# Folding the pooling branch's group map into the input projection, on the chip

**Trace summary.** How to read it: one execution, slowest core, us unless ns; L and a number is a source line. 1 busy time by engine, 2 the same in 40 slices (tenths; PEclk the granted TensorE clock), 3 DMA queues, 4 the chain that set the end, 5 groups by cost and what they waited for, 6 DMA issues and landing times.

```text
span 2663.2 us, 34297 instructions; the slowest of 8 cores (2647.5 to 2663.2 us)
## 1 busy us (share of the span) xinstructions
PE 2544.0 (96%) x12256; PEld 1168.7 (44%) x12256; DVE 1220.7 (46%) x1364; ACT 887.0 (33%) x1241; POOL 557.5 (21%) x844
## 2 busy tenths in 40 slices
PE   1799999999999999999999999999999999999996
PEld 1344444444444444444444444444444444444442
DVE  0456325562345524564245632565335562446523
ACT  4122532234322343234422344223532234322211
POOL 1122211121112232112111223211211123311211
PEclk9999999999999999999999999999999999999998
DMA  8657764667545685466645587455754558545652
GB/s 171 95 68 121 113 98 69 107 115 139 91 76 101 138 145 86 80 113 149 113 70 95 101 167 125 65 104 103 160 92 74 101 124 155 81 81 109 130 76 98
DMA packets 125590, 286.50 MB, mean 108 GB/s; under 512 B 14064, under 2 KB 14192, under 8 KB 125040
## 3 DMA queue, kind: packets, MB, share of 16 engines
q0 software_dynamic: 97344, 183.02, 47.4%
q1 hardware_dynamic: 28080, 101.29, 12.0%
HBM read 433.67 MB, written 33.55 MB: 175 GB/s over the span
## 4 chain that ended last, share of the span: by engine, by line
PE 88%; DMA 5%; DVE 3%; issue 2%; ACT 2%; SPq 0%; DVEq 0%; POOLq 0%; POOL 0%; ACTq 0%
PE ps_z L465 64%; PE ps_z L482 14%; PE ps_z L656 6%; DMA sb_wsl<-ws 2%; PE ps_z L595 2%; DMA sb_cT<-cT 2%; PE ps_z L664 1%; PE ps_z L407 1%; DMA sb_xt<-x 1%; ACT sb_hT L414 0%; DVE sb_xn L697 0%; DMA y<-sb_xn 0%; DVE sb_t L520 0%; DVE sb_t L523 0%; DVE sb_t L527 0%
## 5 line engine op out<-in xcount | busy, mean ns | idle before, releaser
L465 PE MATMUL ps_z<-sb_hT,sb_wsl 128*128 128x512 bf16 x8192 | 1818.6, 381 | 27.3 <-DMA sb_wsl<-ws 20.5
L465 PEld LDWEIGHTS ps_z<-sb_hT,sb_wsl 128*128 128x128 bf16 x8192 | 803.4, 98 | 1003.8 <-issue 45.7
L255 POOL DMA_DIRECT2D sb_wsl<-ws x640 | 346.0, 541 | 1505.4 <-PE ps_z L465 1128.9
L352 POOL TENSOR_TENSOR sb_nwt<-sb_nwt,sb_mhalf 128x1 f32<-128x1 f32 x128 | 122.2, 957 | 582.8 <-DVE sb_nwt L350 549.5
L482 PE MATMUL ps_z<-sb_yb,sb_wsl 128*128 128x512 bf16 x1024 | 231.5, 379 | 0.0
L482 PE MATMUL ps_z<-sb_ya,sb_wsl 128*128 128x512 bf16 x1024 | 231.4, 379 | 0.0
L618 DVE TENSOR_TENSOR sb_t<-ps_z,sb_t 128x1024 f32<-128x1024 f32 x64 | 78.4, 1225 | 330.3 <-ACT sb_t L616 330.3
L656 PE MATMUL ps_z<-sb_wo,sb_mg 128*128 128x512 bf16 x896 | 201.5, 379 | 0.0
L506 DVE SCALAR_TENSOR_TENSOR sb_v<-ps_z,sb_cvec,sb_t 128x1024 f32<-128x1024 f32 x64 | 82.2, 1284 | 249.0 <-PE ps_z L465 248.9
L616 ACT ACTIVATE sb_t<-ps_z,sb_cvec 128x1024 f32<-128x1024 f32 x64 | 71.3, 1115 | 337.0 <-PE ps_z L465 337.0
L513 ACT ACTIVATE sb_t<-ps_z,sb_cvec 128x1024 f32<-128x1024 f32 x64 | 71.3, 1114 | 325.1 <-PE ps_z L465 325.1
(11 more groups left out here) (75 smaller groups left out, 1516.3 us busy)
## 6 DMA issues: line engine op xcount, KB each, us to landing
sb_wsl<-ws POOLq DMA_DIRECT2D x640, 256.0 KB, 4.1
sb_xn<-x SPq DMA_DIRECT2D x64, 512.0 KB, 6.2
y<-sb_xn SPq DMA_DIRECT2D x64, 512.0 KB, 3.0
sb_xt<-x SPq DMA_DIRECT2D x58, 512.0 KB, 5.4
sb_wo<-wo POOLq DMA_DIRECT2D x32, 256.0 KB, 5.8
sb_t<-x SPq DMA_DIRECT2D x6, 512.0 KB, 36.6
sb_ya<-adaw POOLq DMA_DIRECT2D x1, 2048.0 KB, 22.2
sb_yb<-adaw POOLq DMA_DIRECT2D x1, 2048.0 KB, 35.9
```

Source lines behind the costliest of these rows:

```text
L255: lambda e, dst=dst, src=src: e.dma_start(out=dst[:].rearrange("p k n -> p (k n)"), in_=src),
L352: P.op("pool", lambda e: e.tensor_tensor(out=y, in0=a, in1=mhalf[:, 0:1], op=ALU.pow), reads=[bnw, bconst], writes=[bnw])
L465: ins = e.matmul(Z[zb][:, sblk * 512:(sblk + 1) * 512], w[:, k, :], hT[hb][:, k, sblk * 512:(sblk + 1) * 512], start=(k == 0), stop=(k == 7))
```

**Old kernel.**

| what | before |
|---|---|
| measured time, median of 2 runs | 2756.81 us (2703.57 and 2810.04) |
| profiled execution, its time / span of its slowest core | 2664.76 / 2663.2 us |
| spans of the eight cores | 2647.5 to 2663.2 us |
| mean granted TensorE clock of the cores | 0.988 to 0.993 |
| TensorE matmul busy | 2544.0 us (96%), 12256 matmuls |
| VectorE / ScalarE / GpSimd busy | 1220.7 / 887.0 / 557.5 us |
| chain that ended last | TensorE 88%, DMA 5%, VectorE 3% |

**Task.**

```python
h = rmsnorm(x, norm_g[l]) * (1.0 + scale[:, None, :]) + shift[:, None, :]
z = h @ w_in[l] + b_in[l]                       # (32, 2048, 8192), 1024 -> 8192
a_v, a_g, b_B, b_C, b_v, b_g, m_a, m_b = split_cols(z)      # 8 x 1024 columns
# multiscale_pool_residual(u = a_v): group g of 256 channels, window w = 2, 4, 8, 16
pooled_g = trailing_mean(a_v_g, w) - a_v_g
mixed = jnp.einsum("bsgi,gio->bsgo", pooled, pool_w)        # 256 -> 256 per group
y_a = mixed * pool_scale[l] * jax.nn.silu(a_g)
y_b = b_B * causal_depthwise_conv(b_C * b_v, conv_w[l], conv_b[l]) * jax.nn.silu(b_g)
merged = jax.nn.sigmoid(m_a) * (y_a @ w_out_a[l]) + jax.nn.sigmoid(m_b) * (y_b @ w_out_b[l])
x = x + gate[:, None, :] * (merged @ w_o[l])
return rmsnorm(x, final_g)
```

**Patch.** The group map is linear and acts on channels, and the pooling acts on rows, so the map can be applied to the weights of a_v. A new function fold, run once, multiplies the transposed value columns of w_in (a new input, wvt) by pw on TensorE, copies the product as bf16 into the still unused hT[1], and stores it in a DRAM tensor wf. The bias goes the same way into bfold. The first pass takes the value weights from hT[1], the later ones load them from wf. pool_B has no matmul by pw any more; pool_chain writes its result in float32 over U, and the product for ya reads U. The order of the first pass is now conv 0, fold, conv 1, pool 0, conv 2, pool 1, ..., pool 5, conv 7, pool 6, pool 7; the later passes keep theirs. The loads of pw and wvt stand in setup behind the first five weight slots, and the third ada piece is loaded after fold.

```diff
+        def steps(p):
+            conv = [("conv", j) for j in range(8)]
+            pool = [("pool", i) for i in range(8)]
+            if p == 0:
+                out = [conv[0], ("fold", 0), conv[1]]
+                for i in range(8):
+                    out.append(pool[i])
+                    if i + 2 < 8:
+                        out.append(conv[i + 2])
+                return out
+            return [s for i in range(8) for s in (pool[i], conv[i])]
...
+        order = [w for w in weights_in(0) if w[0] != "f"]
+        place = {w: n for n, w in enumerate(order)}
+        stream = [(p, w) for p in range(NPASS) for w in weights_in(p) if p > 0 or w[0] != "f"]
...
-            src = ws_d[n % NCH]
+            kind, idx = stream[n][1]
             dst = wsl[slot]
+            src = wf_d[idx] if kind == "f" else ws_d[place[(kind, idx)]]
             P.dma("pool", "w%d" % slot,
                   lambda e, dst=dst, src=src: e.dma_start(out=dst[:].rearrange("p k n -> p (k n)"), in_=src),
-                  writes=[bws[slot]])
+                  reads=[bwf[idx]] if kind == "f" else [], writes=[bws[slot]])
...
+            P.dma("pool", "spw", lambda e: e.dma_start(out=pw.rearrange("p g k n -> p (g k n)"), in_=pw_d),
+                  writes=[bSA])
+            P.dma("pool", "swv", lambda e: e.dma_start(out=mg[:].rearrange("p k n -> p (k n)"), in_=wvt_d),
+                  writes=[bmg[0]])
...
+
+        def fold():
+            for g in range(4):
+                for h in range(2):
+                    zb = next_z()
+
+                    def mm(e, g=g, h=h, zb=zb):
+                        ins = None
+                        for kl in range(4):
+                            kt = h * 4 + kl
+                            for ih in range(2):
+                                ins = e.matmul(Z[zb][:, kl * 256:(kl + 1) * 256],
+                                               mg[:, g * 2 + ih, kt * 128:(kt + 1) * 128], pw[:, g, ih, :],
+                                               start=(ih == 0), stop=(ih == 1))
+                        return ins
+                    P.op("pe", mm, reads=[bSA, bmg[0]], writes=[bZ[zb]])
+                    src = Z[zb][:].rearrange("p (k o n) -> p o k n", k=4, o=2)
+                    dst = hT[1][:, 2 * g:2 * g + 2, h * 512:(h + 1) * 512].rearrange("p o (k n) -> p o k n", k=4)
+                    wr = [bwv[2 * g], bwv[2 * g + 1]]
+                    if h == 0:
+                        P.op("act", lambda e, src=src, dst=dst: e.activation(out=dst, in_=src, func=AF.Copy),
+                             reads=[bZ[zb]], writes=wr)
+                    else:
+                        P.op("dve", lambda e, src=src, dst=dst: e.tensor_copy(out=dst, in_=src),
+                             reads=[bZ[zb]], writes=wr)
+            zb = next_z()
+
+            def mb(e):
+                ins = None
+                for c in range(8):
+                    g, oi = c // 2, c % 2
+                    for ih in range(2):
+                        ins = e.matmul(Z[zb][:, c:c + 1], pw[:, g, ih, oi * 128:(oi + 1) * 128],
+                                       bvb[:, g * 2 + ih:g * 2 + ih + 1], start=(ih == 0), stop=(ih == 1))
+                return ins
+            P.op("pe", mb, reads=[bSA, bbv], writes=[bZ[zb]])
+            P.op("dve", lambda e: e.tensor_copy(out=bfold[:], in_=Z[zb][:, 0:8]), reads=[bZ[zb]], writes=[bbf])
+            for c in range(8):
+                P.dma("sp", "wf%d" % c, lambda e, c=c: e.dma_start(out=wf_d[c], in_=hT[1][:, c, :]),
+                      reads=[bwv[c]], writes=[bwf[c]])
+            P.dma("pool", "sa2",
+                  lambda e: e.dma_start(out=pieces[2][:].rearrange("p k n -> p (k n)"), in_=adaw_d[2]),
+                  writes=[bpieces[2]])
...
             issue_w(n + NSLOT)
 
         def z_mm(p, zc):
-            n = take_w(p, ("z", zc))
-            slot = n % NSLOT
+            own = p == 0 and zc < 8
             zb = next_z()
             hb = p % 2
-            w = wsl[slot]
+            if own:
+                w = hT[1][:, zc, :].rearrange("p (k n) -> p k n", k=8)
+                bw = bwv[zc]
+            else:
+                n = take_w(p, ("f" if zc < 8 else "z", zc))
+                w = wsl[n % NSLOT]
+                bw = bws[n % NSLOT]
 
             def mm(e):
...
                 return ins
-            P.op("pe", mm, reads=[bws[slot]] + bhT[hb], writes=[bZ[zb]])
-            release_w(n)
+            P.op("pe", mm, reads=[bw] + bhT[hb], writes=[bZ[zb]])
+            if not own:
+                release_w(n)
             return zb
...
-                                                                   bias=c_bin(c), scale=1.0),
-                     reads=[bZ[zb], bconst, bcv, bpw, bfg], writes=[bU[ci]])
+                                                                   bias=bfold[:, c:c + 1], scale=1.0),
+                     reads=[bZ[zb], bbf], writes=[bU[ci]])
...
                 src, bsrc, lo = dst, bdst, nlo
             assert lo == w
-            P.op("dve", lambda e, src=src: e.scalar_tensor_tensor(
-                out=R[ci][:], in0=src[:, 16:TP + 16], scalar=1.0 / w, in1=u[:, 16:TP + 16],
+            lo = 16 + (w - 1 if half == 0 else 0)
+            P.op("dve", lambda e, src=src, lo=lo: e.scalar_tensor_tensor(
+                out=u[:, lo:TP + 16], in0=src[:, lo:TP + 16], scalar=1.0 / w, in1=u[:, lo:TP + 16],
                 op0=ALU.mult, op1=ALU.subtract),
...
-                zb = next_z()
-
-                def mm(e, zb=zb, oi=oi):
-                    ins = None
-                    for sblk in range(2):
-                        for k in range(2):
-                            ins = e.matmul(Z[zb][:, sblk * 512:(sblk + 1) * 512],
-                                           pw[:, g, k, oi * 128:(oi + 1) * 128],
-                                           R[k][:, sblk * 512:(sblk + 1) * 512], start=(k == 0), stop=(k == 1))
-                    return ins
-                P.op("pe", mm, reads=[bR[0], bR[1], bconst, bcv, bpw, bfg], writes=[bZ[zb]])
-                P.op("dve", lambda e, zb=zb, c=c, ti=ti: e.scalar_tensor_tensor(
-                    out=ya[:, c, :], in0=Z[zb][:], scalar=c_psc(c), in1=T1[ti][:], op0=ALU.mult, op1=ALU.mult),
-                    reads=[bZ[zb], bT1[ti], bconst, bcv, bpw, bfg], writes=[bya[c]])
+                P.op("dve", lambda e, oi=oi, c=c, ti=ti: e.scalar_tensor_tensor(
+                    out=ya[:, c, :], in0=U[oi][:, 16:TP + 16], scalar=c_psc(c), in1=T1[ti][:],
+                    op0=ALU.mult, op1=ALU.mult),
+                    reads=[bU[oi], bT1[ti], bconst, bcv, bpw, bfg], writes=[bya[c]])
 
...
             nxt = p + 1 < NPASS
-            for i in range(8):
+            seq = steps(p)
+            pending = []
+            for si, (kind, i) in enumerate(seq):
                 g = i // 2
-                if nxt and i == 6:
-                    prep_front(p + 1, 0)
-                if nxt and i == 7:
-                    prep_norm(p + 1, 0)
-                    prep_front(p + 1, 1)
-                if i % 2 == 0:
-                    pool_A(p, g)
-                    conv_chunk(p, i, hook1=lambda: pool_chain(p, g, 0), hook2=lambda: pool_chain(p, g, 1))
+                if kind == "fold":
+                    fold()
+                    continue
+                if kind == "pool":
+                    if nxt and i == 6:
+                        prep_front(p + 1, 0)
+                    if nxt and i == 7:
+                        prep_norm(p + 1, 0)
+                        prep_front(p + 1, 1)
+                    if i % 2 == 0:
+                        pool_A(p, g)
+                        pending = [lambda g=g: pool_chain(p, g, 0), lambda g=g: pool_chain(p, g, 1)]
+                    else:
+                        pool_B(p, g)
+                    if si + 1 < len(seq) and seq[si + 1][0] == "conv":
+                        continue
+                    for f in pending:
+                        f()
+                    pending = []
                 else:
-                    pool_B(p, g)
-                    conv_chunk(p, i)
+                    if pending:
+                        conv_chunk(p, i, hook1=pending[0], hook2=pending[1])
+                        pending = []
+                    else:
+                        conv_chunk(p, i)
+                    if si + 1 < len(seq) and seq[si + 1][0] == "conv":
+                        continue
+                i = sum(1 for k, _ in seq[:si + 1] if k == "pool") - 1
+                if i < 0:
+                    continue
```

More of the change, by code:

```diff
@@ L17 @@
 NCH = 80
+NWS = 72
 NSLOT = 5
@@ L138, in build_nc @@
     cT_d = dt_in("cT", [128, 8 * nseq])
-    ws_d = dt_in("ws", [NCH, 128, 1024])
+    ws_d = dt_in("ws", [NWS, 128, 1024])
+    wvt_d = dt_in("wvt", [128, 8192])
     adaw_d = dt_in("adaw", [3, 128, 8192])
@@ L145, in build_nc @@
     y_d = nc.dram_tensor("y", [NT, D], F32, kind="ExternalOutput").ap()
```

(87 more changed lines are left out.)

**After the run.** Run time went down by 0.69%.

The kernel took 2653.88 us in the median (lowest 2646.53, 23 runs) against 2688.57 us before (lowest 2664.02, 22 runs). The ratio is 0.9931, with a 95% interval of 0.9908 to 0.9954: 0.7% faster, half of the 1.4% of the forecast sum. The ratio is one of means, and one of the kernel before's counted executions took 2703.57 us where the other eleven took 2664.02 to 2673.57; without it the means give 0.994, a gain of 15 us. The profiled execution took 2651.47 us, 13.3 us less than that of the kernel before.

What follows compares the result with a forecast made beforehand. TensorE was taken to bound the kernel, busy 96% of the span. The sum -55 + 10 + 8 = -37 us gave about 2628 us profiled; the measured time was put between that and 2704, at 2655 us, range 2610 to 2735.

Steps and rivals of the forecast that it cites:

- the forecast sum: Whole kernel: -55 + 10 + 8 = -37 us, or 1.4%, about 2628 us for the profiled execution.
- 55 us saved: TensorE, removed matmuls by the group map: four cost 0.86 us in the chain, 64 groups are 55 us.
- 10 for the fold: First pass, added once: 64 matmuls, 7 us, and 16 tiny ones with a wait for copies; 10 us for all.
- 8 for one wait given back: End of first pass: pool 6 has no convolution chunk to hide its sums, TensorE waits some 8 us, once.
- The stated time of 2655 us: Measured time, put between the 2628 us sum and the earlier kernel's measured times, 2704 at least.
- The step that failed: Start: wvt's load, 18.6 us, falls into the gap after 53 us; input of the first chunk's chain undelayed.
- the gap after 53 us: Loads at the start: room after cT landed at 52.6 us, where wvt's 18.6 us load should fall.
- The rival: Start and loads: wvt delays first chunk 18.6 us, clock drops twice for 10, wf collides for 20; 2710 or more; slower 0.06.
- The 0.86 us for each group of four map matmuls: TensorE's chain: four matmuls by the group map cost 0.86 us, 64 groups 55 us.
- ten sums of 1.23 us less 7 us of gate matmuls: End of first pass, pool 6: ten VectorE operations of about 1.23 us against 7 us of gate matmuls; TensorE waits some 8.

**Why the prediction was right in direction and two to three times too large.**

The forecast was 55 us saved, 10 for the fold and 8 for one wait given back, 37 us in all. The profiled kernels differ by 12.7 us in the mean of the cores (2655.6 to 2642.9 us), a third of the sum, and the timed ratio is 0.9931 (0.9908 to 0.9954), half of it. The stated time of 2655 us, 1 us from the measured median of 2653.88, is luck. The sum gave 2628 us for the profiled execution, which took 2651.47; the 27 us on top came from a first timing of the kernel before (2703.57 us at the least) that eleven later executions put at 2664 to 2674, and they happened to stand in for the gain that did not come. By stages:

| stage | forecast, us | measured, us |
|---|---|---|
| up to the first weight chunk | 0 | +20.6 (72.2 to 92.8) |
| first chunk to first merge chunk | +11.1 | +12.0 (199.2 to 211.2) |
| merge to end | -48.2 | -45.3 (2384.2 to 2338.9) |
| sum | -37.1 | -12.7 |

**The main cause of the missing gain is one instruction that the forecast did not list.** The change puts a copy of 128x8 bias values at the head of VectorE's queue. It takes 0.17 us and waits for a table that lands at 51.6 us, behind the tiles of x. All of VectorE's work on the first pass's normalization stands behind it, so the first weight chunk starts at 92.8 instead of 72.2 us: 20.6 of the 24.4 us by which the sum missed. Put alone into the kernel before, the same copy moved the first chunk to 92.5 us and the mean span from 2655.6 to 2673.4 us. Moved into the fold, it let the changed kernel take 2634.98 us, ratio 0.9897 (0.9880 to 0.9914), and the mean span fell from 2642.9 to 2623.2 us. Of these 19.7 us, 13.2 are the start, 3.6 were given back before the merge (1.9 of them the bias matmuls' wait for the copy), and 10.1 came in the later passes. Those 10.1 were not taken apart, and nothing shows that the copy costs them: added to the kernel before, it left the later passes as they were (2384.2 and 2381.8 us). TensorE's waits for weight slots fell from 14.9 to 8.6 us in the mean of the cores between these two profiles.

**The step that failed** is that the start was put at nothing, on the ground that the load of wvt, the transposed value weights, would fall into the gap after 53 us and leave the input of the first chunk's chain (cT) undelayed. cT did come as before (46.3 us from issue to landing in the mean of the cores, 46.0 before). But the step looked at one new transfer and asked only whether the DMA engines had room. The chain to the first chunk runs through VectorE's queue as well, and the change had a new waiting instruction in it.

**The rival had the size but not the mechanism.** It said that the load of wvt could delay the first chunk by its full 18.6 us. With that load and pw's (the group map's) moved behind the normalization and the copy left, the first chunk was still at 92.8 us. But a smaller piece of it was hidden behind the copy. With the copy moved, VectorE stopped at the modulation sum, which waits for the final norm's weights without reading them; their transfer took 57.5 us in the mean with the early loads and 47.4 without. That held the first chunk at 79.6 us. Moving the loads too, or dropping that wait alone, gave 72.2 and 72.3 us. The start is all that is shown of this second piece. In the time it did not come out: the kernel with copy and loads moved took 2657.17 us or more, and the one without that wait has a ratio of 0.9976 (0.9935 to 1.0017), as some cores ran at a lower clock for a part of the time. Nor did wvt keep to the gap after 53 us: it was issued at 6.6 us and took 65.6 us to land, and on the slowest core the DMA engines' busy share from 52 to 60 us was 1.09 against 0.59 before. The Trainium skill, "DMA: Bandwidth & Descriptors", section "Issuing engines are not separate DMA queues", says that transfers started by different engines run on the same 16 DMA engines and interleave. The trace agrees: a load on SyncE's queue came 10 us later for two loads on GpSimd's.

**What held, and how closely.** The 0.86 us for each group of four map matmuls fits: seven passes of eight groups are 48.2 us, and 45.3 us went from the merge of the first pass to the end. The fit is no closer than that, as the variants at full clock have 47.9 to 55.4 us there. Of the 2.9 us short, 1.4 are a lower clock behind the wait at the end of the first stage (0.91 in the 15 us from 305 us on; 1.00 in those behind the first merge chunk before). Fold took 9 us against 10. The wait at the end of the stage was 11.2 to 11.6 us against 8. The forecast's own terms, ten sums of 1.23 us less 7 us of gate matmuls, are 5.3 and not 8 us. In the trace the sums began 2.3 us after the gate matmuls had begun, since ScalarE had first to read the value chunks; they took 13.8 us, and two products of 2.5 us together stood behind them. The stage then closes: -6.9 for its eight groups, +9.0, +11.3, and -1.4 for a wait of the map matmuls that no longer exists, are +12.0. Giving pool 6 a convolution chunk halved the wait to 5.5 us, with a ratio of 0.9894 (0.9874 to 0.9913), no measurable gain over the 0.9897 of the same kernel without it.

**What to carry to other kernels.**

Go through a diff queue by queue, not only by cost: for every new instruction ask which semaphore it waits for, when that is raised, and what stands behind it on the same engine. A copy of 0.17 us put ahead of its time cost 20 us here, more than the whole fold. After one wait is removed, look at the same queue again, since a second one (here 7 us) can be hidden behind it; and a wait for data that an instruction does not read costs nothing only until some other transfer delays that data. And time the kernel before more than twice before a forecast is put on top of it.

**What the runs showed of the hardware that was not expected.**

With the bias copy and the two loads moved, the four cores of one die were granted a clock of 0.81 of full speed, between the two levels of 1.2 and 2.4 GHz (0.50 and 1.00), from about 293 to 455 us (0.81 to 0.82 in that window on all four). It followed a stretch in which TensorE had waited about 11 us; the other die had 1.00 in the same window, with the same program and the same wait. The first die's median span is 2620.7 us, the second's 2649.6 us. Afterwards the clock was back at 0.99 to 1.00 although the work went on as densely (core 5: 674 matmuls in the 145 us from 455 us on, at 1.00). The Trainium skill, "TensorE: Matmul & The Clock Gate", section "Seeing it yourself", describes a peak-current limiter that takes a die to 13/16 of the clock, which is 0.8125, once three of its cores run dense matmuls, and holds it while the load lasts. The trace agrees on the level, and on the whole die going together in this execution. It differs in that the lower clock passed while the load lasted, and that the other die's four cores, as busy, did not have it. And not every execution has whole dies: in one of 2659.19 us of the same kernel cores 0 and 1 had a mean clock of 0.977 and 0.978, and cores 2 and 3 of the same die 0.989 and 0.990; no trace shows at which level. What sets it off was not found.
